# Mixer output by token tile, with a router on rows without norm and routing of each tile as its logits come

## The edit

The ten groups of the mixer output now go nearly tile by tile, over two PSUM banks, not four. `h` holds two tiles and is loaded tile by tile. The router's matrix is multiplied by the norm's gain once; the rows are turned and routed without norm, in halves of 512 columns, and the logits are multiplied by the inverse root after. The choice and the placing of a tile's tokens are made per tile between the groups. The rows are stored to DRAM without norm: the gain comes in when VectorE (before: ScalarE) takes the turned rows of a block, and the inverse root as a scale of the SiLU and of the result. The table of row numbers comes first, for 32 blocks; the scales follow, and the table of the 18 extra blocks is made during the first experts. The ring keeps 11 places, in another order.

```diff
-THIRD_AT = [ACTS, MATS, MATS + SLOT_BYTES, ACTS + 2 * SLOT_BYTES, ACTS + SLOT_BYTES, ACTS + 3 * SLOT_BYTES,
-            ACTS + 4 * SLOT_BYTES, ACTS + 6 * SLOT_BYTES, MATS + 3 * SLOT_BYTES, MATS + 2 * SLOT_BYTES,
-            ACTS + 5 * SLOT_BYTES]
+THIRD_AT = [ACTS, MATS, ACTS + 6 * SLOT_BYTES, MATS + 2 * SLOT_BYTES, MATS + 3 * SLOT_BYTES, MATS + SLOT_BYTES,
+            ACTS + 2 * SLOT_BYTES, ACTS + SLOT_BYTES, ACTS + 4 * SLOT_BYTES, ACTS + 5 * SLOT_BYTES,
+            ACTS + 3 * SLOT_BYTES]
+OUT_GROUP = [(0, 0), (0, 1), (1, 0), (1, 1), (2, 0), (2, 1), (3, 0), (4, 0), (3, 1), (4, 1)]
+FIRST_HALVES = OUT_GROUP.index((4, 0)) + 1
...
             sp.wait_ge(pv_made, len(GROUP))
             ring_third(0)
-            sp.wait_ge(merged, KD)
-            for t in range(FRAME_TILES):
-                sp.dma_start(h[:, t, :], x_prompt[0, t * P:(t + 1) * P, :]).then_inc(h_loaded, 16)
-            sp.dma_start(h[0:SAMP, FRAME_TILES, :], x_sample[0]).then_inc(h_loaded, 16)
+            load_h(0)
+            load_h(1)
             sp.wait_ge(p_made, 2 * KD)
             ring_third(1)
-            sp.wait_ge(o_made, TILES)
             ring_third(2)
+            sp.wait_ge(merged, KD)
             ring_third(3)
-            sp.wait_ge(o_made, 2 * TILES)
+            load_h(2)
             ring_third(4)
+            load_h(3)
+            load_h(4)
+            sp.wait_ge(o_made, FIRST_HALVES)
             ring_third(5)
             ring_third(6)
-            sp.wait_ge(logits_made, TILES)
-            for i in range(2):
-                sp.wait_ge(hn_stored[i], 16 * (-(-(TILES - i) // 2)))
+            sp.wait_ge(o_made, len(OUT_GROUP))
             ring_third(7)
-            sp.wait_ge(y_stored, 16 * TILES)
+            sp.wait_ge(hsq, len(OUT_GROUP))
             ring_third(8)
-            sp.wait_ge(hn2_ready, TILES)
+            sp.wait_ge(table_out, 2)
             ring_third(9)
-            sp.wait_ge(table_out, 1)
             ring_third(10)
...
+            pe.wait_ge(sb_gated, KD - 3)
+            for i, (t, j) in enumerate(OUT_GROUP):
+                high, low = wo_matrix(j)
+                n, c = TOK_ROWS[t], P * t
+                if i >= 2:
+                    pe.wait_ge(h_ready, i - 1)
+                turn_at, route_at = (1, 3) if i == len(OUT_GROUP) - 1 else (2, 5)
                 for k in range(KD):
...
+                    if k == turn_at and i >= 1:
+                        turn_h(i - 1)
+                    if k == route_at and i >= 1:
+                        route_half(i - 1)
+                    if k == KD - 2 and i in TABLE_IN:
+                        add_to_table(TABLE_IN[i])
+                    if k == KD - 2 and i in RANKS_IN:
+                        count_ranks(RANKS_IN[i])
+                ins.then_inc(o_made, 1)
...
+            for i in range(4):
+                low_wo(1, i)
+            add_mixer(0)
+            for t in range(3):
+                first_mean(t)
+                add_mixer(2 * t + 1)
+                whole_mean(t)
+                if t:
+                    place_tokens(t - 1)
+                inverse_root(t)
+                add_mixer(2 * t + 2)
+                choose(t)
...
+            place_tokens(4)
+            dve.wait_ge(table_made, TILES)
+            dve.tensor_scalar(idx[:, 0:EXPERTS], banks(3, 0, EXPERTS), half[:, :], None, ALU.add).then_inc(table_out, 1)
...
             def take_gate(e, odd):
 
+                act.wait_ge(scales_ready, e + 1)
                 act.wait_ge(thirds_done, e * 3 + 2)
-                act.activation(silu[:, :], ps[:, 2 + odd, 0:F // 2], ACT.Silu).then_inc(silu_done, 1)
+                act.activation(silu[:, :], ps[:, 2 + odd, 0:F // 2], ACT.Silu,
+                               scale=scales[:, odd, 0, 0:1]).then_inc(silu_done, 1)
...
+            take_x(0, 0)
+            take_up(0, 0)
+            take_hidden(0, 0)
+            take_x(1, 1)
+            extra_table()
+            take_up(1, 1)
+            take_hidden(1, 1)
```

More of the change, by code:

```diff
@@ L154, in build @@
         assert place[0] <= REST
[L155 to L161, removed]
+        assert merged_at == MERGED_LO
+        square_h = at("square_h", MERGED_LO + 4 * KD * TOK, [P, HALF_D])
+        slot_hot = at("slot_hot", SLOT_HOT, [P, TOP, TILES, 2, SLOTS])
+        hT = at("hT", TURNED_H, [P, 2, KD // 2, P])
+        place[0] = TURNED_H + 4 * KD * P
         lg8 = sb("lg8", [P, TILES, 8])
-        fm = sb("fm", [P, TILES, EXPERTS])
+        le = sb("le", [P, TILES, EXPERTS])
         best_g = sb("best_g", [P, TILES, 8])
+        assert place[0] <= ACTS + 6 * SLOT_BYTES
+        place[0] = REST
+        ident = sb("ident", [P, P])
+        masks_at = place[0]
+        ident_b = sb("ident_b", [P, P], BF16)
+        mask_p = sb("mask_p", [P, P], BF16)
+        mask_s = sb("mask_s", [P, SAMP], BF16)
+        place[0] = masks_at
         best_e = sb("best_e", [P, TILES, 8])
@@ L168, in build @@
         eg = sb("eg", [P, TILES, GROUPS])
[L169 to L194, removed]
+        assert place[0] <= masks_at + 640
+        place[0] = masks_at + 640
         tri = sb("tri", [P, P], BF16)
@@ L297, in build @@
         pastv_loaded = sem("pastv_loaded")
-        h_loaded = sem("h_loaded")
-        gain_ffn_loaded = sem("gain_ffn_loaded")
+        h_loaded = [sem(f"h_loaded{i}") for i in range(2)]
         ident_made = sem("identity_made")
@@ L367, in build @@
         ranks_made = sem("ranks_counted")
[L368 to L371, removed]
+        slot_ready = sem("slots_chosen")
+        table_made = sem("table_tiles_added")
+        table_out = sem("table_then_scales_then_extra_table_ready")
+        scale_in = sem("slot_scale_and_extra_table_inputs")
+        scale_made = sem("slot_scales_and_extra_table_made")
+        scales_ready = sem("block_scales_ready")
+        y_stored = [sem(f"y_stored{i}") for i in range(2)]
         hn_stored = [sem(f"hn_stored{i}") for i in range(2)]
@@ L613, in _ @@
             pool.dma_start(state_rows[:, :], state_pool).then_inc(pastk_loaded, 16)
-            with nc.allow_non_contiguous_dma(reason="scale by channel, a few KB"):
+            with nc.allow_non_contiguous_dma(reason="scales and gains by channel, a few KB"):
+                pool.dma_start(gain_f[:, :], norm_ffn.rearrange("a (k p) -> p (a k)", p=P)).then_inc(consts_loaded, 16)
+                pool.dma_start(gain_x[:, :, :], norm_ffn.rearrange("a (h p c) -> p (a h) c", p=P, c=KD // 2)).then_inc(
+                    consts_loaded, 16)
                 pool.dma_start(scale_pool[:, :], pool_scale.rearrange("a (k p) -> p (a k)", p=P)).then_inc(consts_loaded, 16)
@@ L666, in _ @@
                 pool.tensor_tensor(mergedT[:, m, :], mergedT[:, m, :], sg[:, m, :], ALU.add).then_inc(merged, 1)
+            pool.wait_ge(p_made, 2 * KD)
+            for buffer in (lg8, best_g):
+                pool.memset(buffer[:, :, :], NEG)
+            pool.memset(best_e[:, :, :], 0.0)
+            pool.memset(hot[:, :, :, :], 0.0)
+            for buffer in (rank, pick):
+                ins = pool.memset(buffer[:, :, :], 0.0)
+            ins.then_inc(route_init, 1)
             y_rows = y_out.rearrange("(t h) n -> t (h n)", h=2)
@@ L725, in around @@
                 if isinstance(e, int) and e == 1:
-                    pool.wait_ge(y_stored, 16 * TILES)
+                    for i in range(2):
+                        pool.wait_ge(y_stored[i], 16 * (-(-(TILES - i) // 2)))
                 if not (isinstance(e, int) and e == 0):
@@ L983, in _ @@
             high_merged(KD - 1)
+            for i in range(4):
+                high_wo(1, i)
             act.activation(stat[:, 0, 7:8], stat[:, 3, 7:8], ACT.Sqrt)
[L986 to L995, removed]
-                    if j == 1:
-                        act.wait_ge(hms, TILES + t + 1)
-                        act.activation(stat[0:n, 2, t:t + 1], stat[0:n, 1, t:t + 1], ACT.Sqrt).then_inc(hroot, 1)
+            for i, (t, j) in enumerate(OUT_GROUP):
+                n = TOK_ROWS[t]
+                act.wait_ge(h_ready, i + 1)
+                if i:
+                    act.wait_ge(hsq, i)
+                act.activation(square_h[0:n, :], h[0:n, t % 2, j * HALF_D:(j + 1) * HALF_D], ACT.Square,
+                               accum_out=stat[0:n, 4 * j, t:t + 1]).then_inc(hsq, 1)
+                act.wait_ge(hT_made, i + 1)
+                if i >= 2:
+                    act.wait_ge(router_halves, i - 1)
+                act.activation(hT[:, i % 2, :, 0:n], ps[:, 4 + i % 2, :].rearrange("p (k n) -> p k n", n=P)[:, :, 0:n],
+                               ACT.Copy).then_inc(hT_out, 1)
+                if j == 1:
+                    act.wait_ge(hms, t + 1)
+                    act.activation(stat[0:n, 2, t:t + 1], stat[0:n, 1, t:t + 1], ACT.Sqrt).then_inc(hroot, 1)
             act.activation(stat[:, 2, 5:6], stat[:, 3, 7:8], ACT.Exp)
@@ L1376, in _ @@
-            route_tile(TILES - 2)
-            turn_tile(TILES - 1)
-            route_tile(TILES - 1)
```

(247 more changed lines are left out.)

339 lines of the change are left out of this document (177 added, 162 removed).

## The program it belongs to

```python
h = h + (sigmoid(g_pool) * (P @ w_pool_out) + sigmoid(g_sb) * (S @ w_sb_out)) @ w_o
x = rms_norm(h, norm_ffn)
cg = x @ w_rg + b_rg                       # 4 groups
g_idx = argmax(cg); p_g = softmax(cg)[g_idx]
fe = (x @ w_re + b_re).reshape(n, 4, 8)    # 32 experts
top_p, top_i = top_k(softmax(fe[rows, g_idx]), 2)
weights = top_p / sum(top_p) * p_g
h = h + sum_k weights[k] * ((silu(x @ w_gate[e_k]) * (x @ w_up[e_k])) @ w_down[e_k])
```

## Where the time went without the edit

| What | Value |
| --- | --- |
| Median of 3 runs | 962.52 us (960.91 to 963.97) |
| Profiled execution, own time | 960.8 us |
| Its span in the trace | 958.6 us |
| TensorE matmuls busy | 803.2 us (84%) |
| VectorE busy | 249.6 us (26%) |
| ScalarE busy | 217.5 us (23%) |
| Bytes moved by DMA | 251.79 MB, mean 263 GB/s |
| Mean granted clock | 0.974 |

### Its profile

One profiled execution on the slowest core, in us unless ns is written; L12 is line 12 of the kernel. 1 busy time (PEld: TensorE's weight loads), 2 busy tenths in 40 slices (PEclk: granted clock), 3 DMA queues, 4 the chain that ended last, 5 costly groups with the idle time before them and its releaser, 6 DMA issues.

```text
span 958.6 us, 11370 instructions
## 1 busy us (share of the span) xinstructions
PE 803.2 (84%) x4540; PEld 505.7 (53%) x4540; DVE 249.6 (26%) x465; ACT 217.5 (23%) x419; POOL 154.4 (16%) x241
## 2 busy tenths in 40 slices
PE   4999999999999998992599999977777777777774
PEld 3777899999777997772233433322222222222221
DVE  4665112334776255448000000000000000000000
ACT  4412322422666343211011111101010101010110
POOL 4010113000000041010122222211111111112110
PEclk9999999999999999995699999999999999999998
DMA  9232233220020075549799999999999999999971
GB/s 311 75 139 89 62 128 127 91 88 1 1 88 2 5 282 187 219 154 414 289 409 415 412 410 411 408 407 417 408 418 410 418 412 415 414 408 413 406 312 32
DMA packets 53023, 251.79 MB, mean 263 GB/s; under 512 B 8867, under 2 KB 8899, under 8 KB 28400
## 3 DMA queue, kind: packets, MB, share of 16 engines
q1 hardware_dynamic: 41264, 230.24, 59.0%
q0 software_dynamic: 10384, 19.82, 7.3%
q10 hardware_dynamic: 1328, 1.05, 0.4%
HBM read 242.82 MB, written 15.59 MB: 270 GB/s over the span
## 4 chain that ended last, share of the span: by engine, by line
PE 56%; DMA 29%; DVE 6%; SPq 5%; ACT 1%; issue 1%; POOLq 0%; ACTq 0%; POOL 0%; DVEq 0%
DMA third<-in_w_up_dram 21%; PE ps L1082 18%; PE ps L1416 10%; DMA third<-in_w_down_dram 6%; SPq L509 5%; PE ps L1434 5%; PE ps L1063 5%; PE ps L1065 5%; PE ps L1064 5%; PE ps L1236 1%; PE ps L1293 1%; DMA xr<-in_x_prompt_dram 1%; PE ps L1270 1%; DMA xg<-hn_dram,in_rows 1%; PE ps L1353 1%
## 5 line engine op out<-in xcount | busy, mean ns | idle before, releaser
L1416 PE MATMUL ps<-third,xT 128*64 128x512 f32 x1024 | 232.8, 600 | 61.2 <-DMA third<-in_w_up_dram 60.5
L1416 PEld LDWEIGHTS ps<-third,xT 128*64 128x64 f32 x1024 | 79.5, 138 | 211.9 <-issue 164.6
L1434 PE MATMUL ps<-third,hidT 128*64 128x512 f32 x512 | 116.9, 597 | 25.3 <-DMA third<-in_w_down_dram 14.3
L1909 DVE TENSOR_TENSOR hid<-silu,ps 128x256 f32<-128x256 f32 x32 | 13.5, 421 | 438.9 <-ACT silu L1016 438.9
L1082 PE MATMUL ps<-hn_hi,raw_matrices_r 128*128 128x288 f32 (+1 forms) x384 | 87.8, 296 | 0.0
L1434 PEld LDWEIGHTS ps<-third,hidT 128*64 128x64 f32 x512 | 37.6, 136 | 82.5 <-issue 60.9
L710 POOL DMA_INDIRECT out_y_dram<-yb,out_rows x32 | 51.5, 1609 | 140.4 <-ACT yb L1022 140.4
L1016 ACT ACTIVATE silu<-ps 128x256 f32<-128x256 f32 x32 | 12.3, 384 | 268.8 <-PE ps L1416 268.8
L1082 PE MATMUL ps<-hn_hi,gate_high_piece 128*128 128x288 f32 x256 | 66.6, 301 | 0.0
L1082 PE MATMUL ps<-hn_lo,gate_high_piece 128*128 128x288 f32 x256 | 65.3, 296 | 0.0
L1082 PEld LDWEIGHTS ps<-hn_hi,raw_matrices_r 128*128 128x128 f32 x384 | 63.7, 188 | 0.0
(11 more groups left out here) (280 smaller groups left out, 1072.9 us busy)
## 6 DMA issues: line engine op xcount, KB each, us to landing
third<-in_w_gate_dram SPq DMA_DIRECT2D x64, 1024.0 KB, 20.5
third<-in_w_up_dram SPq DMA_DIRECT2D x64, 1024.0 KB, 28.8
third<-in_w_down_dram SPq DMA_DIRECT2D x64, 1024.0 KB, 23.5
raw_matrices<-in_w_in_dram SPq DMA_DIRECT2D x7, 2048.0 KB, 8.7
raw_matrices<-in_w_in_dram SPq DMA_DIRECT2D x4, 512.0 KB, 11.6
out_raw<-in_w_pool_out_dram SPq DMA_DIRECT2D x2, 1024.0 KB, 12.7
out_raw<-in_w_sb_out_dram SPq DMA_DIRECT2D x2, 1024.0 KB, 6.3
raw_matrices<-in_w_o_dram SPq DMA_DIRECT2D x1, 2048.0 KB, 9.7
```

What stands on the lines that cost most here:

```text
L1416: ins = pe.matmul(out, xT[:, odd, c, hf, :], mats[:, c, :, s * F // 2:(s + 1) * F // 2], start=(hf + c == 0), stop=(hf == 1 and c == KD // ...
L1434: ins = pe.matmul(banks(6 + odd, 0, BANK, SLOTS, s * SLOTS), hidT[:, k % (KF // 2), k // (KF // 2), :], mat[:, k, s * HALF_D:(s + 1) * HAL ...
```

## Measured

Run time went down by 1.2%.

The change makes the kernel faster by 1.2%: 950.52 us (949.53 to 951.53, 4 runs) against 961.71 us before (960.24 to 963.97, 4 runs), a ratio of 0.9879 with a 95% interval of 0.9864 to 0.9894. That is 11.2 us; the profiled execution has a span of 949.5 us where before had 958.6.

The account below looks back on a forecast made before the run. The DMA's weight stream bounds the expert half, so the end moves with the ring's first release: 962.5 us, less 17 for that release and 2 for a gap closed sooner, gives 943.5; predicted 943 us, range 932 to 954.

Parts of the forecast that it names:

- this release comes 17 us sooner: Path to the first given-back ring place: shorter routing brings it about 17 us sooner, at some 455 us.
- DMA bounds the expert half: Expert half: the DMA is full at 407 GB/s while TensorE still has idle time.
- only the last tile's choice would stay behind its logits: Last logits to row numbers: only the last tile's choice, rank and places remain, 8 us instead of 23.4.
- the last logits would come 2 us sooner: End of the mixer: the last tile has no norm, copy and store to wait for, about 2 us saved.
- an earlier start of the mixer groups and stalls of their closer order cancel: Mixer groups: start up to 3 us earlier, two-bank stalls may cost as much; taken as cancelling.
- gather and first matmuls stay as they are: Row numbers to first release: gather stays 6.73 us, first 16 of 32 matmuls stay half of 8.97 us.
- the ring keeps up, and gives 2 us more by closing the gap: Ring filling: three more thirds land under the mixer, removing about 15 us of later loading; queued thirds give 2 us.
- The way to a slower kernel: Mixer: ten groups each wait 2.5 us, mixer ends 25 us later, about 970 us; slower had 0.06.

## Review

### Why the prediction was right, and where 8 us of it went

The forecast was that the experts' weight stream bounds the end; that it runs with no break from the moment the first of the ring's eleven places (2 MB each, a third of an expert's weights) is given back; that this release comes 17 us sooner; and that a closed gap of the DMA gives 2 us more. The direction was right, and the measured 950.5 us lies in the range, but the gain was forecast as 19 us and is 11.2. The mechanism held; two terms of the sum were mis-sized, the time of the last logits and the filling of the ring.

**The main cause.** The kernel is faster because the DMA idles less before 480 us. The expert weights then stream at 412 GB/s in both kernels, as the windows from 480 to 900 us have it (before, then changed; the last two numbers are the DMA share and GB/s):

```profile
480.00:900.00 420.00, 337.93 (x1526) 128.24 (x1522) 23.69 (x56) 47.20 (x85) 88.98 (x142) 1.00 1.02 412
480.00:900.00 420.00, 336.65 (x1527) 128.28 (x1524) 39.73 (x84) 38.18 (x84) 84.24 (x111) 1.00 1.02 412
```

So the end should follow the bytes that were moved by 480 us. From the GB/s of the windows 336 to 360, 360 to 380, 380 to 430 and 430 to 480 us, times their lengths, with the span of the same execution:

| Kernel | MB moved, 336 to 480 us | Span of that execution, us | Median us of all runs |
| --- | --- | --- | --- |
| before | 37.2 | 958.6 | 961.7 |
| changed | 41.1 | 949.5 | 950.5 |
| changed, first gather about 13 us later | 36.6 | 960.5 | 961.3 |
| changed, three thirds not loaded under the mixer | 36.6 | 958.1 | 961.2 |
| changed, both | 36.8 | 958.8 | 960.3 |
| changed, one third asked for 6 us sooner | 41.4 | 947.3 | 948.9 |

The 3.9 MB between the first two are 9.5 us at 412 GB/s, against 9.1 us between the two spans; worked out in the same way from the kernel before, the other four spans come to within 2 us. Two things had to come together for it, and either one taken back alone lost all of it: with the first gather held back by 13 us the kernel took 961.3 us, with three thirds asked for only after the mixer 961.2 us, and with both 960.3 us. The gain is thus not the routing's or the prefetch's; the stream starts at the later of two times, the first release and the filling of the ring, and the change moved both.

**That DMA bounds the expert half** was right: from 500 to 520 us the DMA has a share of 1.03 and 408 GB/s after, 1.02 and 407 before, with TensorE at 18.1 of 20 us. The Trainium skill's page "DMA: Bandwidth & Descriptors" gives, under "Where 436 GB/s comes from", 435 GB/s as the ceiling of the fabric and says that the memory's share of a core, about 358 GB/s and half of what a stack gives to two cores, binds a load from HBM. Here 412 GB/s were held for 420 us with one core at work, under the first and above the second, so that share did not bind; no run here has a second core that streams.

**That only the last tile's choice would stay behind its logits, 8 us and not 23.4,** was right and a little low in gain: 6.6 us from the last logits at 438.3 to the row numbers at 444.9 us.

**That the last logits would come 2 us sooner** failed: they came 3.4 us later, 438.3 against 434.9 us. The forecast let an earlier start of the mixer groups and stalls of their closer order cancel, and that was right: they started 3.4 us earlier (359.7 against 363.0 us), and TensorE sat idle for 4.0 of the 20 us from 360 to 380, 3.3 of them while VectorE split the second half of the matrix. What the step left out is in the lines of TensorE's mixer stretch. The changed kernel up to 436 us, and then the one before up to 429 us, each up to the end of its last group (line, engine, operation, count | busy us, mean ns | idle before):

```profile
L1118 PE MATMUL ps<-wo_high,merged_hi 128*128 128x512 f32 (+1 forms) x80 | 34.2, 428 | 3.3 <-DVE raw_matrices_r L1809 3.3
...
L1414 PE MATMUL ps<-router,hT 128*128 128x36 f32 (+1 forms) x72 | 8.5, 263 | 0.0
L1401 PE MATMUL ps<-ident,h 128*128 128x128 f32 (+1 forms) x36 | 5.3, 269 | 0.7 <-DVE h L1833 0.7
...
L1433 PE MATMUL ps<-hot_token,slot_hot 128*128 128x32 f32 x12 | 1.6, 254 | 0.0
L1425 PE MATMUL ps<-hot_b,tri 128*128 128x32 bf16 x3 | 0.5, 180 | 0.0
```

```profile
L1353 PE MATMUL ps<-router,hn2T 128*128 128x36 f32 x52 | 6.2, 274 | 0.0
L1344 PE MATMUL ps<-ident,hn 128*128 128x128 f32 x32 | 4.1, 272 | 0.0
```

Turning, routing and table matmuls among the groups are busy for 15.9 us after and 10.3 before. These busy times overlap with the next matmul's; counted in TensorE's timeline from each start to the next start, they take 11.6 us after and 8.2 before, 3.4 us more. The 240 matmuls of the mixer take 59.8 and 56.9 us by the same count, 2.9 us more, in part because the one right behind an inserted piece takes 0.31 to 0.34 us and not 0.23 (26 of them after, 6 before). TensorE is full there (50.00 of 50 us from 380 to 430), so these 6.3 us push the last group back; it ended at 435.4 and not at 428.6 us, and 6.3 + 4.0 - 3.4 = 6.9 us account for these 6.8. Only 3.4 us came off behind it, since the stretch from the last group to the last logits shrank from 6.3 to 2.9 us. Work that is moved under a full engine isn't hidden. That this order is what delayed the logits is read from the trace; a kernel without it wasn't run.

**That gather and first matmuls stay as they are** was right in sum, 15.4 us from the row numbers to the first release against 15.3, but partly by luck. From the row numbers to the first of the 16 matmuls it was 9.0 us against 9.7, and the 16 matmuls took 6.5 us against 5.5. The gather itself landed after 4.2 us and not 6.7, but TensorE turned its rows only 1.8 us later, when the scales' table was done (5.1 us of matmuls at the granted clock of 0.50): work that was moved beside the gather had become what the release waited for. No run has that table later, so what this is worth wasn't tested. So the release came 23.4 - 6.6 - 3.4 = 13.4 us sooner (460.4 against 473.6 us in SyncE's timeline, 13.3), where 17 were forecast.

**That the ring keeps up, and gives 2 us more by closing the gap** failed in its sign. SyncE asks for the thirds in order, and its wait for the scales' table stood ahead of the last two of the eleven, thirds 9 and 10, though only third 10 lies where the scales are made from. Both were asked for at 452.4 us or later, after 3.9 us in which the DMA had run dry; at the release it still had these thirds to load until about 463.5 us. The 13.3 us became 13.3 - (463.5 - 460.4) = 10.2, against 9.1 in the spans and 11.2 in the medians. With third 9 asked for 6 us sooner the gap closed, 1.9 us of idle DMA came up before the release instead, and the median was 948.9 us, not clear of the changed kernel's 950.5. Of the 8 us between forecast and result, 3.7 us are thus a later release (17 against 13.3) and some 5 us the ring (3.1 lost where 2 more were hoped for); that these make 8.8 is within the 2 us by which bytes and spans disagree.

**The way to a slower kernel,** mixer groups that each wait 2.5 us for the two banks and the reloaded rows, didn't come: TensorE has no idle time between 380 and 430 us.

### What to carry to other kernels

Where a stream of weights bounds the rest of a kernel, its start has two conditions, the first place given back and the ring filled; look up both times, and count a change by the later of them, for here either one taken back lost all 11 us. Work that is moved under a stage is free only on an engine with idle time there: matmuls put among those of a full TensorE pushed its last group back by 6.3 us, and so the logits. Look in the issuing queue's timeline for a place that waits on a buffer needed only by a later step, for the DMA can be dry while the queue waits in order.

### What wasn't expected of the hardware

The first expert starts at TensorE's lower clock. From 440 to 455 us, with TensorE busy for 2.0 to 4.2 of each 5 us, the granted clock of the changed kernel was 0.50, that is 1.2 GHz, and it was still 0.55 from 455 to 460, with the engine full. The first expert's first 16 matmuls took 6.5 us up to the release (453.9 to 460.4), the next 16 took 3.4 us, at 1.00. So 3 us of the path to the first release are the clock's. In the kernel before, the same 16 took 5.5 us (468.1 to 473.6, with 0.81 from 470 to 475 us), so that 1 us of the shorter routing's gain went there. This isn't the price of a short routing, though: with the first gather held back by 13 us the 16 took 6.5 us too, and with one third asked for sooner, and the routing short, they took 5.5. Why the clock rose sooner in some runs stays open.

The first gather takes longer when the DMA is full beside it. In the changed kernel, where the DMA was nearly idle from 449 us on, it landed 4.2 us after its issue at 446.0 us. In the kernel before and in the four variants, with thirds loaded beside it, it took 6.7 to 7.2 us. With one third asked for 6 us sooner it took 7.24 us, and TensorE, done with the scales, waited 1.27 us for it; so filling the ring earlier costs a little of the release:

```profile
447.69 7.24 DMA xg<-hn_dram,in_rows
...
454.97 1.12 PE L1487 MATMUL ps<-ident,xg 128*128 128x128 f32 x4 [1.27 <-DMA xg<-hn_dram,in_rows]
```
